# The k product of an eight-core decoder layer: from token-stationary with staging and transposes to weight tiles held in the array

### What does this kernel compute?

```python
h = x * (1.0 + sc1) + sh1
cuts = [ATT_W, 2 * ATT_W, 3 * ATT_W, 3 * ATT_W + SSM_W, 3 * ATT_W + SSM_W + D_MODEL]
q, k, v, u, ga, gb = jnp.split(h @ lp['w_in'], cuts, axis=-1)
...
att = _stick_breaking(q, k_all, v_all, lp['sb_bias'], n_ctx).reshape(bsz, t, ATT_W)
y_s, h_last = _s5(u, ssm_h0, ...)
y_s = jax.nn.gelu(y_s)
y_s = y_s * jax.nn.sigmoid(y_s @ lp['w_glu'] + lp['b_glu'])
merged = jax.nn.sigmoid(ga) * (att @ lp['w_att_br']) + jax.nn.sigmoid(gb) * (y_s @ lp['w_ssm_br'])
x = _layernorm(DN_ALPHA * x + (1.0 + g1) * (merged @ lp['w_out']), ...)
h2 = x * (1.0 + sc2) + sh2
...   # up-projection 2048 -> 11264, causal convolution, gated product, down-projection 5632 -> 2048
```

### What does the change do?

The two blocks of k (4 units each, 512 columns wide) become four blocks of two units, each 256 columns (two heads) wide and 8 row tiles deep; the weights are packed for that on the host, and a unit stays 1 MB. In a unit TensorE holds each of 16 weight tiles of 128x128 as the stationary operand and streams the 264 token columns of hT, so the product comes out with channels on partitions. ScalarE copies one head's bank to kT and VectorE the other's. The copies of k to staged and new_rows, the steps kv2 and kv3 with their transposes, and their reads are gone; kv0 and kv1 are now uT0 and uT1, kv4 and kv5 are vn0 and vn1. Side steps that came after kv2 or kv3 take the slots that these leave.

```diff
--- before.py
+++ after.py
@@ -46,6 +46,7 @@
 HALF = GROUPS // 2
 BLOCK = 512
 KU = 4
+KEY_COLS, KEY_TILES = 2 * HD, 2 * KU
 RING = 7
 LEAD = 4
 GATES_LATE = 4
@@ -117,7 +118,8 @@
     for x in inputs:
         units += rest[:LEAD] + x[-1:]
         rest = rest[LEAD:]
-    wide = [x for kind in ("k", "v") for m in range(AW // BLOCK) for x in block(kind, m, D)]
+    wide = [("k", m, u, KD // KEY_TILES) for m in range(AW // KEY_COLS) for u in range(KD // KEY_TILES)]
+    wide += [x for m in range(AW // BLOCK) for x in block("v", m, D)]
     rest, late = rest[:-GATES_LATE], rest[-GATES_LATE:]
     assert len(WIDE_GAPS) == len(wide) and sum(WIDE_GAPS) == len(rest)
     for x, gap in zip(wide, WIDE_GAPS):
@@ -140,6 +142,8 @@
 WIDE = ("u", "k", "v")
 ENDS = [n for n, (k, m, u, c) in enumerate(UNITS) if u == c - 1]
 WIDE_ENDS = [n for n in ENDS if UNITS[n][0] in WIDE]
+WIDE_NO = {UNITS[n][:2]: i for i, n in enumerate(WIDE_ENDS)}
+U_ENDS, V_ENDS = ([n for n in WIDE_ENDS if UNITS[n][0] == kind] for kind in "uv")
 
 ADA_GROUPS = [(j, KD // KU + j) for j in range(ADA_BLOCKS)]
 ADA_GROUPS += [tuple(range(m, m + KU)) for m in range(G1 // KU, G2 // KU, KU)] + [(G2 // KU, G2 // KU + 1, G2 // KU + 2), (G2 // KU + 3,)]
@@ -191,7 +195,7 @@
 STEPS += [f"O1{i}" for i in range(HALF_BATCHES)] + [f"t1{i}" for i in range(CHUNK)] + ["-"] * Y_LATE + ["Y1"]
 PAGE_STEPS = [f"P{p}" for p in range(PAGES + 1)]
 ATT_STEPS = ["Z", "-", "-", "-", "-", "-", "CS", "-", "-", "PV", "PT"]
-STEP_AFTER = {WIDE_ENDS[1] + 1 + i: f"kv{i}" for i in range(2)} | {n + (2 if i == 4 else 1): f"kv{i}" for i, n in enumerate(WIDE_ENDS) if i >= 2}
+STEP_AFTER = {WIDE_ENDS[1] + 1 + m: f"uT{m}" for m in range(2)} | {n + 2 - m: f"vn{m}" for m, n in enumerate(V_ENDS)}
 
 
 def place(steps, first):
@@ -212,7 +216,7 @@
 assert SSM_OVER <= GLU_FIRST and ATT_OVER <= ATT_FIRST
 STEP_NO = {s: i for i, s in enumerate(s for s in (STEP_AFTER[n] for n in sorted(STEP_AFTER)) if s[0] not in "-t")}
 
-STEP_READS = {s: 2 if s in ("kv2", "kv3", "PV", "BT") else 1 for s in STEP_NO}
+STEP_READS = {s: 2 if s in ("PV", "BT") else 1 for s in STEP_NO}
 READS_BEFORE, _r = {}, 0
 for _s in STEP_NO:
     READS_BEFORE[_s] = _r
@@ -420,6 +424,8 @@
                 if n >= RING:
                     sp.wait_ge(S["unit_done"], n - RING + 1)
                 name, block = ("win", IN_BLOCK[kind] + m) if kind in IN_BLOCK else (kind, m)
+                if kind == "k":
+                    block, u = IN_BLOCK[kind] + m // 2, m % 2 * 2 + u
                 if n < len(UNITS) - 1:
                     sp.dma_start(ring[n % RING][:], w_d[name][block, u]).then_inc(landed[n % RING], 16)
                 else:
@@ -613,7 +619,8 @@
             pool.wait_ge(S["x_kept"], 2)
             for p in range(4, PAGES):
                 fetch(vpage[p], cv_d, p, S[f"v_landed{p}"])
-            pool.wait_ge(S["side_read"], READS_BEFORE["kv5"] + 1)
+            pool.wait_ge(S["wide_act"], len(WIDE_ENDS))
+            pool.wait_ge(S["side_read"], READS_BEFORE["vn1"] + 1)
             pool.wait_ge(S["wide_dve"], len(WIDE_ENDS))
             pool.dma_start(kt_d, kT[:, :, SEQ - OWN:TW]).then_inc(S["out_stored"], 16)
             pool.dma_start(v_own_d, v_tok[P - OWN:P, 1, :]).then_inc(S["out_stored"], 16)
@@ -684,11 +691,19 @@
                 w = ring[n % RING]
                 ready(kind, m, u)
                 pe.wait_ge(landed[n % RING], 16 * (n // RING) + 16)
+                if kind in WIDE and u == 0 and WIDE_NO[kind, m] >= 2:
+                    pe.wait_ge(S["wide_act"], WIDE_NO[kind, m])
+                    pe.wait_ge(S["wide_dve"], WIDE_NO[kind, m])
+                if kind == "k":
+                    for k in range(KEY_TILES):
+                        kk = u * KEY_TILES + k
+                        for head in range(2):
+                            at = k * KEY_COLS + head * HD
+                            last = t.matmul(bank[2 + head][:, 0:TW], w[:, at:at + HD], hT[:, kk, :], start=(kk == 0), stop=(kk == KD - 1))
+                    last.then_inc(S["unit_done"], 1)
+                    return
                 if kind in WIDE:
-                    i = 2 * WIDE.index(kind) + m
-                    if u == 0 and i >= 2:
-                        pe.wait_ge(S["wide_act"], i)
-                        pe.wait_ge(S["wide_dve"], i)
+                    i = WIDE_NO[kind, m]
                     if u == 0 and i == 1:
                         pe.wait_ge(S["swapped"], 3)
                     for k in range(KU):
@@ -747,26 +762,17 @@
                     return
                 pe.wait_ge(S["side_read"], READS_BEFORE[name])
                 kind, rest = name[0], name[1:]
-                if name[:2] == "kv":
-                    i = int(name[2:])
-                    pe.wait_ge(S["wide_act"], max(i, 1) + 1)
-                    pe.wait_ge(S["wide_dve"], max(i, 1) + 1)
-                    st, sq = staged[i % 2], new_rows[0 if i < 2 else i % 2]
-                    if i < 2:
-                        for c in range(KU):
-                            t.transpose(bank[6][:, c * P:(c + 1) * P], st[:, 1, c * P:(c + 1) * P], ident)
-                            last = t.transpose(bank[7][:, c * P:(c + 1) * P], sq[:, c * P:(c + 1) * P], ident)
-                    elif i < 4:
-                        for c in range(KU):
-                            for tt in range(2):
-                                at = c % 2 * SEQ + tt * P
-                                t.transpose(bank[6 + c // 2][:, at:at + P], st[:, tt, c * P:(c + 1) * P], ident)
-                        borrow_turned(name)
-                        for c in range(KU):
-                            last = t.transpose(turned_rows[:, c, :], sq[:, c * P:(c + 1) * P], ident)
-                    else:
-                        last = t.matmul(bank[7][0:ST, :], const("add4s"), sq[:], start=True, stop=True)
-                elif name[0] == "V" :
+                if name[:2] == "uT":
+                    pe.wait_ge(S["wide_act"], 2)
+                    pe.wait_ge(S["wide_dve"], 2)
+                    for c in range(KU):
+                        t.transpose(bank[6][:, c * P:(c + 1) * P], staged[int(name[2])][:, 1, c * P:(c + 1) * P], ident)
+                        last = t.transpose(bank[7][:, c * P:(c + 1) * P], new_rows[0][:, c * P:(c + 1) * P], ident)
+                elif name[:2] == "vn":
+                    m = int(name[2])
+                    pe.wait_ge(S["wide_act"], WIDE_NO["v", m] + 1)
+                    last = t.matmul(bank[7][0:ST, :], const("add4s"), new_rows[m][:], start=True, stop=True)
+                elif name[0] == "V":
                     b = int(rest)
                     pe.wait_ge(S["v_ready"], b + 1)
                     for gg in range(GB):
@@ -804,6 +810,7 @@
                         last = t.matmul(bank[6][q * QUAD:(q + 1) * QUAD, c * 2 * NT:(c + 1) * 2 * NT], c1[:, hf * HALF + gg:hf * HALF + gg + 2, :].rearrange("p g n -> p (g n)"),
                                         hs[:, 0, gg:gg + 2, :].rearrange("p g t -> p (g t)"), start=True, stop=True)
                 elif name == "PV":
+                    pe.wait_ge(S["wide_dve"], len(WIDE_ENDS))
                     pe.wait_ge(S["s_w"], 2)
                     for h in range(HEADS):
                         cols = slice(h * QP, (h + 1) * QP)
@@ -838,6 +845,7 @@
                         for c in range(2):
                             last = t.transpose(bank[5][:, (2 + c) * P:(3 + c) * P], score_rows[:, c * P:(c + 1) * P], ident)
                 elif name == "Z":
+                    pe.wait_ge(S["wide_dve"], WIDE_NO["k", AW // KEY_COLS - 1] + 1)
                     for h in range(HEADS):
                         for tt in range(2):
                             t.matmul(bank[3 + tt][:, h * QP:(h + 1) * QP], kT[:, h, tt * P:(tt + 1) * P], qT[:, h, 0:QP], start=True, stop=True)
@@ -927,18 +935,18 @@
             def read_wide(i):
 
                 act.wait_ge(S["unit_done"], WIDE_ENDS[i] + 1)
-                kind, m = i // 2, i % 2
-                if i >= 2:
-
-                    act.wait_ge(S["side_done"], STEP_NO[f"kv{1 if i < 4 else 3}"] + 1)
-                    act.wait_ge(S["u_moved"], 8 * 16)
-                to = v_tok[:, 0, m * BLOCK:(m + 1) * BLOCK] if kind == 2 else staged[i % 2][:, 0, :]
-                if kind == 0:
-                    own.mark(a.activation(to, wide_bank(i, 0)[:], ACT.Identity, scale=const("valid")[:, 0:1]))
+                kind, m = UNITS[WIDE_ENDS[i]][:2]
+                if kind == "u":
+                    own.mark(a.activation(staged[m][:, 0, :], wide_bank(i, 0)[:], ACT.Identity, scale=const("valid")[:, 0:1]))
+                elif kind == "k":
+                    own.mark(a.activation(kT[:, 2 * m, :], bank[2][:, 0:TW], ACT.Copy))
                 else:
-                    own.mark(a.activation(to, wide_bank(i, 0)[:], ACT.Copy))
-                if i:
-                    own.mark(a.activation(new_rows[0 if i == 1 else i % 2][:], bank[4][:], ACT.Copy))
```

(46 more changed lines are left out.)

### What did one profiled run look like?

How to read it: one execution, slowest core, us unless ns; L and a number is a source line. 1 busy time by engine, 2 the same in 40 slices (tenths; PEclk the granted TensorE clock), 3 DMA queues, 4 the chain that set the end, 5 groups by cost and what they waited for, 6 DMA issues and landing times.

```text
span 1095.0 us, 11939 instructions; the slowest of 8 cores (1086.3 to 1095.0 us)
## 1 busy us (share of the span) xinstructions
PE 825.3 (75%) x4066; PEld 277.6 (25%) x4066; DVE 237.0 (22%) x707; ACT 107.7 (10%) x222; POOL 169.1 (15%) x287
## 2 busy tenths in 40 slices
PE   2597889998988889698998765766666666666664
PEld 0032233333333323232352221212112212111111
DVE  1000000011324736310312123232222222200022
ACT  0111110011111011100321000100000000000000
POOL 3539851203520103000300000000000000000000
PEclk9999889999999999998989996999999999999998
DMA  9999999999999999999989999999999999999992
GB/s 286 339 339 332 339 345 298 327 342 341 333 336 329 334 343 334 332 340 340 315 303 321 342 345 329 340 345 342 330 341 341 340 337 338 338 341 344 337 337 97
DMA packets 52026, 358.96 MB, mean 328 GB/s; under 512 B 6424, under 2 KB 6952, under 8 KB 9856
## 3 DMA queue, kind: packets, MB, share of 16 engines
q1 hardware_dynamic: 48096, 344.94, 93.1%
q0 software_dynamic: 2864, 9.83, 2.9%
q10 hardware_dynamic: 1008, 3.44, 1.1%
HBM read 356.24 MB, written 0.90 MB: 326 GB/s over the span
## 4 chain that ended last, share of the span: by engine, by line
DMA 61%; PE 34%; DVE 2%; issue 2%; ACT 1%; SPq 0%; POOL 0%; DVEq 0%; POOLq 0%; ACTq 0%
DMA ring<-w_up 20%; DMA ring<-w_win 15%; DMA ring<-w_down 12%; PE bank L698 12%; PE bank L724 11%; DMA ring<-w_ada 9%; DMA ring<-w_out 4%; PE bank L719 3%; PE bank L703 2%; DMA ring<-w_att 1%; PE bank L736 1%; PE bank L815 1%; PE bank L798 0%; PE bank L811 0%; PE bank L773 0%
## 5 line engine op out<-in xcount | busy, mean ns | idle before, releaser
L724 PE MATMUL bank<-ring,h2T 128*48 128x512 f32 x704 | 170.0, 603 | 95.3 <-DMA ring<-w_up 85.0
L698 PE MATMUL bank<-ring,hT 128*128 128x512 f32 x384 | 182.0, 630 | 22.2 <-DMA ring<-w_win 18.4
L719 PE MATMUL bank<-ring,c_pad 128*8 128x512 f32 (+3 forms) x768 | 114.0, 660 | 51.0 <-DMA ring<-w_ada 50.8
L724 PE MATMUL bank<-ring,fT 128*40 128x512 f32 x352 | 85.6, 605 | 45.3 <-DMA ring<-w_down 45.2
L698 PEld LDWEIGHTS bank<-ring,hT 128*128 128x128 f32 x384 | 75.4, 201 | 128.4 <-issue 128.0
L724 PEld LDWEIGHTS bank<-ring,h2T 128*48 128x48 f32 x704 | 45.7, 123 | 205.1 <-issue 205.1
L925 ACT ACTIVATE rows<-bank 128x512 f32<-128x512 f32 x59 | 35.2, 597 | 630.2 <-PE bank L724 514.9
L724 PE MATMUL bank<-ring,h_own 128*48 128x512 f32 x320 | 74.3, 598 | 10.2 <-DMA ring<-w_win 10.1
L632 POOL COPY conv_out<-ext 128x8 f32<-128x8 f32 x22 | 4.2, 191 | 402.4 <-DVEq L1116 402.4
L724 PEld LDWEIGHTS bank<-ring,fT 128*40 128x40 f32 x352 | 21.9, 117 | 105.6 <-issue 105.6
L1111 DVE TENSOR_REDUCE ext<-bank 128x136 f32<-128x272 f32 x22 | 9.7, 442 | 178.6 <-PE bank L736 178.6
(11 more groups left out here) (313 smaller groups left out, 616.4 us busy)
## 6 DMA issues: line engine op xcount, KB each, us to landing
ring<-w_ada SPq DMA_DIRECT2D x96, 1024.0 KB, 18.0
ring<-w_up SPq DMA_DIRECT2D x88, 1024.0 KB, 19.9
ring<-w_win SPq DMA_DIRECT2D x64, 1024.0 KB, 18.3
ring<-w_down SPq DMA_DIRECT2D x43, 1024.0 KB, 19.6
ring<-w_out SPq DMA_DIRECT2D x16, 1024.0 KB, 19.5
ring<-w_ssm SPq DMA_DIRECT2D x8, 1024.0 KB, 16.4
ring<-w_att SPq DMA_DIRECT2D x8, 1024.0 KB, 13.3
ring<-w_glu SPq DMA_DIRECT2D x4, 1024.0 KB, 17.8
```

Source lines behind the costliest of these rows:

```text
L698: t.matmul(wide_bank(i, tt)[:], hT[:, kk, tt * P:(tt + 1) * P], cols, start=(kk == 0), stop=(kk == KD - 1))
L719: last = t.matmul(acc[k * QUAD:k * QUAD + width, :], c_pad[:, kk, at:at + width], cols, start=(u == 0 and m == blocks[0]), stop=(u == coun ...
L724: last = t.matmul(acc[rows_, :], a[:, kk, :], cols, start=(kk < 2), stop=(u == count - 1 and k >= KU - 2))
```

### What were the times without the change?

| | before |
|---|---|
| time, median of 3 runs | 1093.18 us (1091.2 to 1093.39) |
| profiled execution, its own time | 1096.54 us |
| its span (slowest core, core 7) | 1095.0 us |
| spans of the 8 cores | 1086.3 to 1095.0 us |
| PE busy | 825.3 us (75%) |
| DVE, ACT, POOL busy | 237.0, 107.7, 169.1 us |
| moved by DMA | 358.96 MB, mean 328 GB/s |
| L698, PE, the 128x512 products of k, v and u with 128 tokens | 182.0 us busy, 384 records |
| L703, PE, the same with the 8 new tokens | 31.8 us busy, 192 records |

### What did the forecast say?

The weight stream was taken to bound the kernel where the change acts, so 5 to 10 us less PE work would nearly all be absorbed, leaving 0.5 to 1.5 us less: 1092.2 us, range 1088.8 to 1095.5.

### Faster or slower?

Run time stayed within half a per cent, up by 0.31%.

| | before | changed |
|---|---|---|
| time, median | 1093.19 us (14 runs) | 1097.3 us (14 runs, 1093.89 to 1099.99) |
| ratio, 95% interval | 1 | 1.0031 [1.0018, 1.0043] |
| profiled execution: its time | 1096.54 us | 1098.1 us |
| spans of the 8 cores there | 1086.3 to 1095.0 us | 1087.2 to 1095.8 us |
| PE busy on the slowest core | 825.3 us | 820.1 us |

By the means of the executions that are left the changed kernel is slower by 0.31%, about 3.4 us (by the medians 4.1 us), though TensorE does less. The two profiled executions differ less than that (1.6 us), so the cause can't be read from that pair alone.

The account below looks back on a forecast made before the run.

Parts of the forecast that it names:

- the weight stream bounds the kernel where k is computed: From 210 to 370 us the queues are 0.99 busy at 337 GB/s; PE has 16.5 us of 160 free.
- The 19.75 us that the prediction called a wait: Wait for a weight unit on the chain, following the window that loses 5 to 10 us of PE work.
- The new k unit: 32 records of 264 columns: 7.3 to 8.3 us against 8.1 now, gaining nothing or up to 0.8 us, eight times.
- The transposes of a step: In kv2 and kv3: 1.06 us for eight records of half a step's first bank, some 2 us of PE each.
- The way to the other side: Unhidden weight loads make a k unit 10.6 us, the ring runs dry, time about 1096.5 us; chance of slower 0.13.
- the last of the sum: Nearly all saved PE work is absorbed in waiting; recovered transfer rate and the rest give 0.5 to 1.5 us less.
- the slots of v and attention stay: The larger transfer loss, 314 GB/s from 510 to 590 us, belongs to v and attention, whose slots stay.

### Why was the prediction wrong?

The forecast was no change, 1092.2 us within 1088.8 to 1095.5. The changed kernel takes 1097.3 us, 1.0031 [1.0018, 1.0043] of the time before. Step by step:

- That the weight stream bounds the kernel where k is computed was right. With TensorE's work cut, the stream's 120th MB arrived at 384.9 us instead of 384.8, and TensorE's free time from 210 to 370 us grew from 16.4 to 22.8 us (means over the cores). The 19.75 us that the prediction called a wait is one transfer from issue to landing, in which TensorE sat idle for 3.6 us only; its successor in the changed kernel took 28.39 us, 11.9 of them idle. A kernel with the old product and about the same TensorE time taken out was no faster in time (ratio 1.0002 [0.9978, 1.0027]).
- The new k unit was put at 7.3 to 8.3 us, by scaling a 384-column product. It took 7.12 us against 8.07 before: a record every 222 ns, with a weight load of 195 ns hidden behind it. The estimate was too high, likely because the short group it was scaled from carries its start and end. The transposes of a step were put at 2 us; the eight of staged, all of them and not half a step's, took 1.06 us and the four of the new rows 0.45. Neither changed anything, as the saving is absorbed.
- The way to the other side that was named, loads that don't hide and a unit of 10.6 us, did not happen. The kernel got slower another way, and that the 1096.5 us named for this one lies near the measured 1097.3 is chance.
- The step that failed was the last of the sum: that, with less work on TensorE and equal bytes, only a return of 0.5 to 1.5 us was left to count. The new way of making k was given no cost beyond its TensorE time. In its place came a loss of 1.7 to 2.2 us in the mean span and of 3.4 us in the time of the slowest core. The main cause of the loss, as far as the runs narrow it, is the new path of k as a whole, its product with the copies and waits around it, at unchanged or smaller TensorE time; the mechanism is open. Every kernel with the whole of it had a higher mean of its eight core spans: the changed kernel +2.2 us [+0.5, +3.7] on one chip and +2.2 us [+1.0, +3.3] on another, with the old slots +2.0 us [+0.5, +3.3], with the saved TensorE work put back +1.7 us [+0.7, +2.7]. The kernels with the old product, one with the side steps moved as in the changed kernel and one lightened by the saved work, had -0.2 us [-1.7, +1.2] and -0.7 us [-1.5, 0.0].
- No profile shows the loss where the k units are computed, which is up to the stream's 102nd MB. On one chip the 120th MB came at 382.9 us in the changed kernel, at 382.9 with the saved work put back and at 382.7 in the lightened old kernel. The kernel with the work put back fell 2.1 us behind the lightened one after the 160th MB. With one profile of each, what ties the new path to a loss that late is not shown.
- The prediction said that the slots of v and attention stay. The units of v and the later attention steps did, but the state-space steps and the nine page steps of the attention, P0 to P8, move up by one and then two slots, and with them the reads of the cache pages (408.9 us instead of 416.2). It was overlooked, and it costs nothing that was seen: the old kernel with this placement alone was at -0.2 us.
- The longer idle gaps and the lower clock after them (0.83 to 0.90 against 0.90 to 1.00 from 350 to 400 us) look like the cause and aren't: the lightened old kernel has both, at 0.86 to 0.93, and no loss, and filling the gaps in the new one left +1.7 us.
- Part of the loss is likely in the long stretches at a granted clock of 0.81, in which one core fell 4.9 us of transfer behind another. The changed kernel had a mean clock under 0.948 on 29 of 72 cores where before had it on 47 of 208, and on 11 of 88 where before had it on 9 of 224. But without any such core the loss is there too: 1090.5 us against 1087.3, and 1090.2 us with the saved work put back; and the cores at 0.948 or more, taken alone, had spans 1.3 and 1.7 us longer than those of before. That the new path of k brings these stretches on is argued, not shown.
- Why the new path costs this is not settled. With only the TensorE instructions of k swapped into the old kernel the mean span rose by 2.5 us [+0.5, +4.4], with those of k and v it changed by -1.2 us [-3.5, +1.2], and with the old instructions put into the new kernel it rose by 3.0 us [+0.5, +5.7]. In that last kernel 39 of 72 cores had a mean clock under 0.948, and the others averaged 1083.0 us where those of before had 1083.2, so its rise goes largely with the low clock (with the bound at 0.94 the others are 1.2 us longer). Against the new instructions as the cause stands the kernel with k and v both in the new form. An offset of 1 to 3 us that comes with each built program and not with its k product would explain the odd one. That offset is the less likely account of the loss as a whole, since three different programs with the new path had 1.7 to 2.2 us, but nothing here rules it out: no program was built twice with only its layout changed.
- The range was too narrow. It rested on three times of before within 2.2 us. The changed kernel's own 14 lie from 1093.89 to 1099.99 us.

### What carries over to other kernels?

Where the weight stream bounds a stage, TensorE time saved in it bought nothing by itself: 6.4 us more of free TensorE time from 210 to 370 us left the stream's 120th MB where it was. Look at the engine's idle time, and not at the chain's transfer steps, which run from issue to landing; and price the change at zero with a margin on both sides as wide as the spread of the kernel's own executions. For effects of 0.2 to 0.3% on eight cores the mean of the core spans, with the granted clock beside each, says more than the time of the slowest core. Doubling the suspected cost is worth a run: it was the run with k and v both swapped that kept the tidy explanation from being told.

### What did the runs show of the hardware?

- A float32 product of 128x128 weights with 264 columns comes at 222 ns a record with a 195 ns load hidden behind it: a unit took 7.12 us where the form that holds the tokens took 7.10 us in 16 records of 512 columns, so swapping which operand is held cost TensorE nothing at this width.
- A third level of the granted clock, 0.8125 for over 100 us on two neighbouring cores, came and went within one execution (means of 0.81 and 0.80 from 400 to 550 us, 1.00 and 0.91 from 550 to 570) while the other six had 0.93 to 0.97 from 400 to 550 us; PE on those two was 98% busy.
- Low clocks behind idle gaps cost no time that was seen in a stage that the weight stream bounds: in the changed kernel TensorE was idle for 2 to 4 us at a time and then at 1.2 GHz for 7 to 10 us, and the old kernel lightened to the same free time had a mean clock of 0.86 to 0.93 from 350 to 400 us and a mean span 0.7 us shorter.
